# Turning the attention probabilities by transposing DMAs instead of TensorE, in a hybrid attention block with five score banks

### What is the reference?

```python
h = _rmsnorm(x, pre_norm[l]); proj = h @ w_in[l]
# differential: two softmaxes of 64-wide heads, a = p[:, 0] - lam * p[:, 1], values 128 wide
# stick-breaking:
log_rest = where(strict, log_sigmoid(-z), 0.0)
tail = cumsum(log_rest, axis=3, reverse=True) - log_rest
a = where(strict, exp(log_sigmoid(z) + tail), 0.0)
# forgetting: softmax(q k^T * scale + c_q - c_k), causal
# memory: softmax over 256 memory keys, heads 128 wide
y = concatenate([...]) * silu(gate)
x = x + _rmsnorm(y @ w_out[l], post_norm[l])
```

### What does the change do?

Each chunk of probabilities is first split in SBUF: ScalarE casts the float32 chunk to a float16 high half, GpSimd subtracts to get the low half (`DVE_LOW` is 0 for every kind, so VectorE takes none). SyncE then issues one transposing DMA a chunk, which turns both halves from the split ring (4 slots) to the turned ring (5 slots), both in SBUF. The TensorE transposes, the two "turned" banks and the ScalarE and VectorE reads of them are gone; the two banks join the score banks, now five. The rows become a ring of 11 chunks. In the stick-breaking units the second sigmoid (beta) is written in place in the score bank; the scan and the weighting on VectorE read it there, so that a bank is free only after the weighting. The scheduler's ranks and assumed lengths are new.

```diff
-S_BANKS, T_BANKS, J_BANKS, PT_RING, ROWS = 3, 2, 2, 4, 4
+DVE_LOW = {"mem": 0, "stick": 0, "diff": 0, "forget": 0}
+S_BANKS, J_BANKS, PT_RING, SPLIT_RING, ROW_RING, ROWS = 5, 2, 5, 4, 11, 8
...
-                q["turn"].append((("turn", tau), ("turn", g, ch),
-                                  [ready] + ([("lo", tau - T_BANKS)] if tau >= T_BANKS else []),
-                                  w * 2 * PE_ROW, PE_LAG))
...
+                q["turn"].append((("turn", tau), ("turn", g, ch), [("lo", tau)] + space,
+                                  1.27, 2.0))
...
+                    if op == "turn":                                    # SyncE
+                        tau, m, k0, tiles = args[1]
+                        split_done(sp, tau)
+                        if tau >= PT_RING:
+                            sp.wait_ge(pv_done, tau - PT_RING + 1)
+                        sp.dma_start_transpose(
+                            turned[tau % PT_RING][:, 0:2 * tiles * P].rearrange("p (k q) -> p k q", q=P),
+                            split[tau % SPLIT_RING][:, 0:2 * tiles * P]).then_inc(turned_in[tau % PT_RING], 16)
...
-                            pe.wait_ge(stick_beta, plan.stick_at[q] + 1)    # score bank free
+                            pe.wait_ge(weighed, plan.stick_at[q] + 1)
...
-                def turn(g, tau, m, k0, tiles):                         # TensorE
...
-                    for k in range(tiles):
-                        last = nc.tensor.transpose(t_bank[tau % T_BANKS][:, k * P:(k + 1) * P],
-                                                   row(g, m)[:, (k0 + k) * P:(k0 + k + 1) * P], ident[:, :])
-                    last.then_inc(t_full, 1)
...
-                    pe.wait_ge(t_free, tau + 1)                         # in mix
+                    turned_landed(pe, tau)
...
-                                turned[:, tau % PT_RING, a, k * P:(k + 1) * P],
+                                turned[tau % PT_RING][:, (a * tiles + k) * P:(a * tiles + k + 1) * P],
...
-                        nc.scalar.copy(turned[:, tau % PT_RING, 0, 0:w], t_bank[tau % T_BANKS][:, 0:w]) \
-                            .then_inc(t_hi, 1)
...
+                        if tau >= SPLIT_RING:
+                            turned_landed(act, tau - SPLIT_RING)
+                        nc.scalar.copy(halves_of(tau, 0, w), scored(n, 0, w)).then_inc(split_hi, 1)
...
+                    if op == "lo":                                      # GpSimd
+                        tau, m, k0, tiles = args[1]
+                        w = tiles * P
+                        pool.wait_ge(split_hi, tau + 1)
+                        nc.gpsimd.tensor_tensor(halves_of(tau, 1, w), scored(plan.chunk_at(g, m, k0), 0, w),
+                                                halves_of(tau, 0, w), ALU.subtract).then_inc(low_pool, 1)
...
-                    nc.vector.tensor_tensor_scan(out=u[:, ::-1], data0=u[:, ::-1], data1=u[:, ::-1],
+                    nc.vector.tensor_tensor_scan(out=u[:, ::-1], data0=u[:, ::-1], data1=s_bank[n % S_BANKS][:, 0:w],
...
-                    nc.vector.tensor_tensor(mine, mine, temps[:, after:after + keys], ALU.mult) \
+                    nc.vector.tensor_tensor(mine, s_bank[n % S_BANKS][:, 0:keys], temps[:, after:after + keys], ALU.mult) \
...
-                        nc.vector.tensor_tensor(turned[:, tau % PT_RING, 1, 0:w],
-                                                t_bank[tau % T_BANKS][:, 0:w],
-                                                turned[:, tau % PT_RING, 0, 0:w], ALU.subtract) \
-                            .then_inc(t_free, 1)
```

More of the change, by code:

```diff
@@ L45 @@
 BANK = 512
-PE_ROW = 1.07 / 2400.0
+PE_ROW = 1.01 / 2400.0
 PE_LAG = 0.17
@@ L51 @@
 RANK = {
[L52 to L57, removed]
-}
-AHEAD = {0: 0.93, 1: 0.52, 2: 0.14, 3: 0.14}
-SLACK, LATE = 1.04, 4.77
-S_BANKS, T_BANKS, J_BANKS, PT_RING, ROWS = 3, 2, 2, 4, 4
+    "pe": {"gate": -0.56896, "y": 1.56608, "mix": 1.81576, "score": 1.91373, "project": 2.24014},
+    "act": {"take": -0.91779, "job": 0.18730, "beta": 6.62052, "stick": 7.44050, "convert": 7.47892,
+            "hi": 7.82832, "exp": 8.61381},
+    "dve": {"lo_dve": 0.01806, "low": 0.16152, "widen": 0.62739, "weigh": 0.73995, "near": 4.00482,
+            "post": 5.45962, "scan": 7.57977, "combine": 7.79788, "copy": 8.13881},
+    "pool": {"root": 0.00000, "lo": 1.00000},
+    "sp": {"stacks": 0.00000, "pairs": 0.50000, "turn": 0.80000, "strip": 1.00000, "sums": 2.00000,
+            "store": 3.00000, "near_in": 4.00000},
+}
+AHEAD = {0: 0.10000, 1: 0.51500, 2: 0.57902, 3: 0.81774}
+SLACK, LATE = 1.97436, 5.18846
+DVE_LOW = {"mem": 0, "stick": 0, "diff": 0, "forget": 0}
+S_BANKS, J_BANKS, PT_RING, SPLIT_RING, ROW_RING, ROWS = 5, 2, 5, 4, 11, 8
 Q, K, V, G = range(4)
@@ L139, in __init__ @@
                     tau += 1
+        self.tau_of, self.freed_by = {}, {}
+        for g in range(self.n_steps):
+            for tau, m, k0, _ in self.t_chunks[g]:
+                n = self.chunk_at(g, m, k0)
+                self.tau_of[n] = tau
+                self.freed_by[n] = ("lo", tau)
+                if self.kinds[g] == "diff":
+                    self.freed_by[self.chunk_at(g, 1, k0)] = ("combine", tau)
+        n = max(self.freed_by) + 1
         self.stick_n = [n for g in range(self.n_steps) if self.kinds[g] == "stick" for n, *_ in self.chunks[g]]
         self.stick_at = {n: at for at, n in enumerate(self.stick_n)}
+        self.edges, edge = {}, 0
+        for g, (t, i) in enumerate(self.steps):
+            if self.kinds[g] == "stick":
+                for chunk, _, c, w in self.chunks[g]:
+                    edge += c + w == (i + 1) * P
+                    self.edges[chunk] = edge
         self.soft_before = [0]
@@ L151, in __init__ @@
         self.orders = {e: [] for e in ENGINES}
+        self.low_count = {}
         self.run()
@@ L179, in chunk_at, with low_on_dve @@
         return next(n for n, r, c, _ in self.chunks[g] if r == m and c == k0 * P)
+    def low_on_dve(self, g, tau):
+        every = DVE_LOW[self.kinds[g]]
+        return every and tau % every == 0
     def queues(self):
@@ L191, in queues @@
                     old = n - S_BANKS
-                    need.append(("beta", old) if old in self.slots else ("copy", old))
-                if g >= 2:
-                    need.append(("turn", self.t_chunks[g - 2][-1][0]))
+                    need.append(("weigh" if old in self.slots else "copy", old))
                 if kind == "diff" and i == 0:
@@ L208, in queues @@
                     need = [("score", n)]
+                    if c + w == (i + 1) * P and n >= ROW_RING:
+                        need.append(self.freed_by[n - ROW_RING])
                     if n == self.first_chunk[t]:
@@ L215, in queues @@
                     one = 0.052 + w * 0.00083
-                    q["stick"].append((("beta", n), ("stick", g, ch), need, 2 * one, 0.12))
-                    q["scan"].append((("scan", n), ("scan", g, ch), [("u", n)], 0.1 + w * 0.00232, 0.0))
-                    q["weigh"].append((("weigh", n), ("weigh", g, ch), [("scan", n), ("beta", n)],
+                    edge = 0.2 if c + w == (i + 1) * P else 0.0
+                    q["stick"].append((("u", n), ("stick", g, ch), need, one + edge, 0.15))
+                    q["beta"].append((("beta", n), ("beta", g, ch), [("u", n)], one, 0.12))
+                    q["scan"].append((("scan", n), ("scan", g, ch), [("beta", n)], 0.1 + w * 0.00215, 0.0))
+                    q["weigh"].append((("weigh", n), ("weigh", g, ch),
+                                       [("scan", n)] + ([self.freed_by[n - ROW_RING]] if n >= ROW_RING else []),
                                        0.075 + w * 0.00104, 0.08))
                 else:
-                    q["copy"].append((("copy", n), ("copy", g, ch), [("score", n)], 0.2 + w * 0.00104, 0.0))
+                    q["copy"].append((("copy", n), ("copy", g, ch),
+                                      [("score", n)] + ([self.freed_by[n - ROW_RING]] if n >= ROW_RING else []),
+                                      0.2 + w * 0.00104, 0.0))
             if kind != "stick":
@@ L241, in queues @@
                     ready = ("weigh" if kind == "stick" else "exp", self.chunk_at(g, m, k0))
-                q["turn"].append((("turn", tau), ("turn", g, ch),
-                                  [ready] + ([("lo", tau - T_BANKS)] if tau >= T_BANKS else []),
-                                  w * 2 * PE_ROW, PE_LAG))
[L245 to L249, removed]
+                split = [("turn", tau - SPLIT_RING)] if tau >= SPLIT_RING else []
+                q["hi"].append((("hi", tau), ("hi", g, ch), [ready] + split, 0.10 + w * 0.00058, 0.2))
+                if self.low_on_dve(g, tau):
+                    q["lo_dve"].append((("lo", tau), ("lo", g, ch), [("hi", tau)], 0.075 + w * 0.00104, 0.08))
+                else:
+                    q["lo"].append((("lo", tau), ("lo", g, ch), [("hi", tau)], 0.145 + w * 0.00189, 0.1))
```

(90 more changed lines are left out.)

34 lines of the change are left out of this document (13 added, 21 removed).

### What does the profiler show before the change?

How to read it: one execution, slowest core, us unless ns; L and a number is a source line. 1 busy time by engine, 2 the same in 40 slices (tenths; PEclk the granted TensorE clock), 3 DMA queues, 4 the chain that set the end, 5 groups by cost and what they waited for, 6 DMA issues and landing times. The chain is left out here.

```text
span 2924.0 us, 76171 instructions
## 1 busy us (share of the span) xinstructions
PE 2737.3 (94%) x29978; PEld 1970.3 (67%) x29978; DVE 2154.1 (74%) x5964; ACT 1616.5 (55%) x4307; POOL 194.4 (7%) x854
## 2 busy tenths in 40 slices
PE   2679999999999999999999999999999999779998
PEld 2357777778777777787777777877777778534443
DVE  6555898888768988888689988786898888631111
ACT  4324665557756655677566556675665566631212
POOL 0000001310000013100000131000001310000000
PEclk6789999999999999999999999999999999989999
DMA  3232102020111120211111202102112010153331
GB/s 105 69 92 59 44 20 71 16 58 24 43 43 40 29 71 16 54 27 33 53 38 31 71 16 51 29 28 58 38 30 69 10 38 24 48 183 102 107 110 43
DMA packets 178810, 152.82 MB, mean 52 GB/s; under 512 B 10988, under 2 KB 169588, under 8 KB 178444
## 3 DMA queue, kind: packets, MB, share of 16 engines
q1 hardware_dynamic: 178008, 146.90, 18.3%
q0 software_dynamic: 448, 1.05, 0.1%
HBM read 79.66 MB, written 26.84 MB: 36 GB/s over the span
## 5 line engine op out<-in xcount | busy, mean ns | idle before, releaser
L1074 PE MATMUL job<-wt,big 128*128 128x128 f16 x10752 | 684.3, 219 | 15.3 <-DVE gate_s L1354 13.7
L1074 PE MATMUL job<-big,wt 128*128 128x512 f16 x2688 | 667.6, 380 | 6.0 <-PEq L621 4.1
L1074 PEld LDWEIGHTS job<-wt,big 128*128 128x128 f16 x10752 | 632.1, 98 | 59.6 <-DVE gate_s L1354 21.5
L1448 DVE TENSOR_TENSOR turned_halves<-turned,turned_halves 128x512 f16<-128x512 f32 (+3 forms) x864 | 490.1, 588 | 93.6 <-ACT turned_halves L1227 90.9
L1227 ACT CAST turned_halves<-turned 128x512 f16<-128x512 f32 (+3 forms) x864 | 426.2, 520 | 217.0 <-PE turned L1134 212.5
L1240 ACT ACTIVATE rows<-rows,neg_max 128x512 f32<-128x512 f32 (+3 forms) x704 | 449.2, 642 | 87.4 <-DVE neg_max L1320 85.9
L1134 PE MATMUL turned<-ident,rows 128*128 128x128 f32 x2848 | 437.6, 276 | 11.1 <-DVE turned_halves L1448 6.5
L1120 PE MATMUL scores<-stack 128*128 128x512 f16 (+3 forms) x1600 | 425.5, 347 | 8.6 <-DMA stack<-planes 6.2
L1149 PE MATMUL mixed<-values,turned_halves 128*128 128x64 f16 (+1 forms) x8544 | 411.5, 199 | 5.2 <-issue 2.3
L1149 PEld LDWEIGHTS mixed<-values,turned_halves 128*128 128x128 f16 x8544 | 373.9, 98 | 59.1 <-DVE turned_halves L1448 17.8
L1074 PEld LDWEIGHTS job<-big,wt 128*128 128x128 f16 x2688 | 250.7, 98 | 237.1 <-issue 7.5
(11 more groups left out here) (147 smaller groups left out, 2666.1 us busy)
## 6 DMA issues: line engine op xcount, KB each, us to landing
stack<-planes SPq DMA_DIRECT2D x160, 192.0 KB
ws<-w_in SPq DMA_DIRECT2D x56, 512.0 KB, 4.0
y_halves<-y_out_halves SPq DMA_DIRECT2D x64, 256.0 KB, 2.5
rows<-y_halves SPq DMA_DIRECT2D x16, 1024.0 KB, 7.9
rows<-x SPq DMA_DIRECT2D x16, 512.0 KB, 3.6
ws<-w_out SPq DMA_DIRECT2D x16, 512.0 KB, 3.9
stack<-x SPq DMA_DIRECT2D x16, 512.0 KB, 4.7
out<-stack SPq DMA_DIRECT2D x16, 512.0 KB, 2.9
```

Source lines behind the costliest of these rows:

```text
L1074: last = nc.tensor.matmul(dst, lhs, rhs, start=(k0 == 0 and q == 0), stop=(k1 == KT and q == len(pairs) - 1))
L1448: nc.vector.tensor_tensor(turned[:, tau % PT_RING, 1, 0:w], t_bank[tau % T_BANKS][:, 0:w], turned[:, tau % PT_RING, 0, 0:w], ALU.subtract) \
```

### How long did it take before?

| | |
|---|---|
| time, median of 3 runs | 2929.37 us (2929.01 to 2929.6) |
| the profiled execution | 2925.86 us, span 2924.0 us |
| PE busy | 2737.3 us, 94% of the span |
| PEld busy (overlaps PE) | 1970.3 us, 67% |
| DVE (VectorE) busy | 2154.1 us, 74% |
| ACT (ScalarE) busy | 1616.5 us, 55% |
| POOL (GpSimd) busy | 194.4 us, 7% |
| mean granted TensorE clock | 0.973 |

### What did the forecast say?

TensorE was taken to bound the attention stage: 2929 us less 438 us of transposes gives 2491, plus 75 us for latency and order makes 2566, so about 2565 us, range 2480 to 2760.

### Faster or slower?

New time over old: 0.9978, so close to no change.

| | before | after |
|---|---|---|
| time, median of 20 runs each | 2929.65 us | 2923.48 us (2918.07 to 2928.49) |
| ratio after/before | | 0.9978, 95% interval 0.9971 to 0.9985 |
| span of the profiled execution | 2924.0 us | 2922.3 us |
| PE busy | 2737.3 us | 2498.5 us |
| mean granted TensorE clock | 0.973 | 0.957 |

What follows compares the result with a forecast made beforehand.

Steps and rivals of the forecast that it cites:

- TensorE is the limit: Attention stage, 150 to 2550 us: TensorE busy 2327 of 2400 us, VectorE 1991, ScalarE 1474, GpSimd 191.
- 437.6 us of busy time: Attention stage: 2848 float32 transposes leave TensorE and nothing is added there, so the time could fall from 2929 to 2491 us.
- I allow 75 us more: Attention stage: allowance for the chunk's longer path, SyncE's shared queue and less slack against VectorE; 2491 + 75 = 2566 us.
- At that rate 187 MB take 680 us: Transposing DMAs: 2848 tiles in two 32 KB halves, at the 274 GB/s of the queue before while busy.
- Even a third of that rate would just fit: Transposing DMAs: 187 MB at a third of 274 GB/s would still fit a stage of some 1960 us.
- The transposes share SyncE's queue with the stack and weight loads: SyncE's queue: sharing named among latency and order effects eating into the gain, within the 75 us allowed.
- GpSimd below TensorE: Attention stage: low halves at twice VectorE's 490 us put GpSimd at some 1170 us; three and a half times makes it the limit.
- The score bank held until the weighting: Stick-breaking steps: the longer hold leaves TensorE less slack against VectorE, part of the 75 us allowed.
- The rival named in the forecast: Transposing DMAs at a quarter of 274 GB/s take 2730 us and set the stage; kernel near 3250 us; chance of slower 0.11.

### Why was the prediction wrong?

The forecast was 2565 us, 2480 to 2760, from 2929; measured were 2923.48 us.

The main cause: the transposes were exchanged for a DMA hop (a DMA from the split ring to the turned ring, between split and mix), and TensorE, whose instructions are in a fixed order, waited for its landings. With that DMA left out, its slots joined in one ring of nine and everything else kept, the kernel took 2699.8 us, 224 us less. In the changed kernel TensorE's gaps rose from 49.5 to 286.7 us, and the stage had 188 us at 1.2 GHz, where it had had none. More gaps and slower work took back 237 + 89 us of the 330 us freed; about 61 of the 89 us are the lower clock.

Point by point:

- **"TensorE is the limit": right before the change, and not after.** It was busy 2327 of 2400 us before, 2089 after, with no other engine near full. The forecast compared busy sums of engines, and by these the stage would have fit in 1960 us.
- **"437.6 us of busy time", all of it taken as gain: a mis-sized term.** Busy time of a group counts the tail of each last matmul, during which the next group already runs. From each transpose's start to the next start it was 330.0 us. In the kernel before one chunk shows it: four transposes are busy 0.61 us from 1900.93, but the next instruction starts at 1901.37, 0.44 us later. This alone makes the best case 2929 - 330 = 2599 us; with the forecast's 75 us it would still have been 2674 us, inside the range. VectorE shows the like: the low halves were 490 us of busy time, and without them it fell from 1991 to 1663 us, not to the 1500 forecast, though its reductions (398 and 401 us) and scans (346 and 347 us) stayed as they were.

```profile
1900.93 0.61 PE L1134 MATMUL turned<-ident,rows 128*128 128x128 f32 x4
1901.37 0.27 PE L1170 MATMUL job<-ident,y_f 128*128 128x128 f32 x1
```

- **"I allow 75 us more" for latency and order: the step that failed.** It cost 326 us (237 + 89). The DMA, with its issue on SyncE, accounts for 224 of them; with it left out 102 us remained, already more than the 75. The allowance was put beside the 73 us of idle time before, in a kernel whose mixes waited 1.4 us in all for the turned halves. Nothing in it priced a hop that takes 2.3 to 7.8 us from issue to landing.
- **"At that rate 187 MB take 680 us": off by 1.7.** The transposes moved 163 GB/s of the sixteen engines' busy time, so 1142 us (an estimate, with loads and stores as quick as before). "Even a third of that rate would just fit" does not come out of its own numbers: at 91 GB/s 187 MB take some 2050 us, more than the 1960 us of the stage, and the loads and stores come on top. The DMA queue was busy 57.4% of the span. As plain copies, at 358 GB/s, the hop still cost 117 us over none, so the rate of the transposes is not the whole of it. It counts where the DMA engines are nearly full, at 0.96 over one forgetting unit: the four forgetting units took 561 us, 530 with half the bytes, 504 with plain copies and 489 with no DMA. The Trainium skill, Advanced Engine Details and Errata, section X-Bar Transpose (TRN2), states that transposing DMAs are as fast as regular ones, with 350 to 400 GB/s expected. The trace disagrees for these copies within SBUF of 64 to 256 KB: 163 GB/s transposing, 358 GB/s plain.
- **"The transposes share SyncE's queue with the stack and weight loads": named, and not priced.** Stack copies of 0.6 us each went out in a row ahead of a needed transpose: 8 or 12 at the start of a differential unit and 21 at that of a forgetting unit. Putting two transposes ahead of the later copies at these starts made the kernel 34 us faster; leaving the copies out from the second lane on gave 103 us, an upper bound. The transposes themselves hold SyncE 1.25 us each, plain copies 0.47 us.
- **GpSimd below TensorE: right in its busy time, and not free.** Its low halves took 863 us, 1.76 times VectorE's 490, where twice was assumed; in all it was busy 1060 us of 2400, where some 1170 were forecast. With the DMA left out it did the same work in a kernel 224 us faster, so it is not the main brake. But a slot of the ring that holds the probability rows comes free only after its subtraction: in that kernel VectorE waited 83 us for this, and TensorE 31.2 us for the score banks that VectorE frees, where it had waited 0.3 us before the change.
- **The score bank held until the weighting: harmless in size.** TensorE waited 1.7 us in the changed kernel for a weighting to free a bank; 21.6 us were for the reductions of the other units. The second sigmoid in place did not lengthen the scan (1089 ns mean against 1092). The stick-breaking units are among those that got shorter, 216 to 197 us each in the later lanes, while the differential units went from 170 to some 185 us.
- **The rival named in the forecast** (a DMA at a quarter of 274 GB/s that sets the stage, 3250 us) did not come true: the rate was 163 GB/s, and what the DMA cost was its landing time in an ordered stream, its place in SyncE's queue, the clock and, in the forgetting units above all, its rate.

Telling the scheduler, which fixes the order, to assume each landing 1 us later did not help: 2944.7 us against 2923.5. The waits for landings halved and those for score banks grew by 36 us. How the 224 us divide is known only in overlapping parts: 106 us go with plain copies in place of transposing ones, 55 with half the bytes, at least 34 with a better order on SyncE. The clock was not tried by itself, and the 102 us that stay without the DMA were not divided: their cause is open. The Trainium skill, DMA: Bandwidth & Descriptors, section Rules for kernel authors, advises issuing a DMA early and waiting late, so that its fixed cost overlaps. The kernel does so, by five slots, and most landings are hidden (TensorE shows 108 waits for them over 864 chunks); the rest is enough to cost most of the gain.

### What carries over to other kernels?

Work taken off a full engine is worth its start-to-start time, not its busy time, and only if what replaces it arrives in time: here a DMA hop in a statically ordered stream brought a spread of landing times (2.3 to 7.8 us), a place in an in-order issue queue, and 188 us at the lower TensorE clock. Before such a change, list what else that queue issues and how long one issue holds it; here some twenty issues of 0.6 us stood ahead of the longest wait (12.9 us), and reordering them was worth 34 us. When the engines' busy sums say that a stage will fit and none is near full afterwards, look at the queue that issues and at the clock.

### What did the runs show of the hardware that was not expected?

- A transposing DMA within SBUF holds SyncE 1.25 us at the median, almost whatever its size (1.20 us for 64 KB, 1.26 us for 256 KB); a plain DMA of the same bytes 0.47 us.
- Transposing costs the DMA engines 2.2 times a plain copy of the same bytes: 163 GB/s (173 GB/s with the high half alone) against 358 GB/s, estimates from the queue's busy share as above.
- A GpSimd subtraction of 128 x 512 float32 into float16 has a median of 1.16 us, and VectorE's instructions did not become longer beside 863 us of them (copy out of PSUM 589 ns mean, 586 before).
- Of 32 gaps of TensorE over 2 us, 29 had time at 1.2 GHz in them or shortly behind; work at that clock outside the gaps came to 122 us.
